# Reordering the split-precision products of the projections and the up-projection

**Profiler page.** How to read it: one execution, slowest core, us unless ns; L and a number is a source line. 1 busy time by engine, 2 the same in 40 slices (tenths; PEclk the granted TensorE clock), 3 DMA queues, 4 the chain that set the end, 5 groups by cost and what they waited for, 6 DMA issues and landing times.

```text
span 306.0 us, 5961 instructions; the slowest of 8 cores (304.1 to 306.0 us)
## 1 busy us (share of the span) xinstructions
PE 298.5 (98%) x2373; PEld 289.0 (94%) x2373; DVE 237.8 (78%) x438; ACT 178.7 (58%) x319; POOL 67.2 (22%) x48
## 2 busy tenths in 40 slices
PE   8999899999989999999999999999999999999996
PEld 6898798889979999999999999999999999999995
DVE  2793878978997975999999999999999975555510
ACT  3784958657476755776675575675675543333310
POOL 1000000000000000747546546546544000000000
PEclk9999999999999999999999999999999999999999
DMA  7986844252544863575565664564565668777300
GB/s 175 346 252 169 200 140 135 73 178 98 154 132 129 247 192 114 155 225 182 196 202 151 199 207 145 202 205 148 199 187 147 185 180 276 203 188 223 102 19 17
DMA packets 16983, 52.61 MB, mean 172 GB/s; under 512 B 1811, under 2 KB 4156, under 8 KB 16956
## 3 DMA queue, kind: packets, MB, share of 16 engines
q1 hardware_dynamic: 16956, 52.23, 56.3%
HBM read 51.16 MB, written 1.06 MB: 171 GB/s over the span
## 4 chain that ended last, share of the span: by engine, by line
PE 93%; DVE 3%; ACT 2%; issue 1%; POOL 0%; DVEq 0%; POOLq 0%
PE psum L510 29%; PE psum L512 28%; PE psum L511 28%; PE psum L641 1%; PE psum L597 1%; PE psum L691 1%; PE psum L618 1%; DVE w_lo L410 1%; PE psum L525 1%; PE psum L557 1%; DVE scratch L1024 1%; ACT w_hi L737 1%; PE psum L554 0%; ACT w_hi L743 0%; ACT u_hi L758 0%
## 5 line engine op out<-in xcount | busy, mean ns | idle before, releaser
L510 PE MATMUL psum<-u_hi,w_hi 128*128 128x258 f32 (+2 forms) x496 | 146.1, 294 | 0.8 <-DVE u_lo L971 0.7
L512 PE MATMUL psum<-u_hi,w_lo 128*128 128x258 f32 (+2 forms) x496 | 142.4, 287 | 0.0
L511 PE MATMUL psum<-u_lo,w_hi 128*128 128x258 f32 (+2 forms) x496 | 142.0, 286 | 0.0
L737 ACT ACTIVATE w_hi<-w_raw 128x1024 fp32r<-128x1024 f32 (+1 forms) x91 | 93.6, 1033 | 33.2 <-PE psum L512 33.2
L410 POOL TENSOR_TENSOR w_lo<-w_raw,w_hi 128x512 fp32r<-128x512 f32 x40 | 66.1, 1673 | 164.9 <-ACT w_hi L737 164.9
L410 DVE TENSOR_TENSOR w_lo<-w_raw,w_hi 128x1024 fp32r<-128x1024 f32 (+1 forms) x71 | 84.1, 1189 | 20.8 <-ACT w_hi L737 20.7
L510 PEld LDWEIGHTS psum<-u_hi,w_hi 128*128 128x128 f32 x496 | 94.7, 191 | 3.5 <-issue 1.3
L511 PEld LDWEIGHTS psum<-u_lo,w_hi 128*128 128x128 f32 x496 | 95.2, 192 | 0.4
L512 PEld LDWEIGHTS psum<-u_hi,w_lo 128*128 128x128 f32 x496 | 94.8, 191 | 0.0
L510 PE MATMUL psum<-g_hi,w_hi 128*128 128x256 f32 (+1 forms) x240 | 67.6, 282 | 1.3 <-DVE w_lo L410 1.3
L512 PE MATMUL psum<-g_hi,w_lo 128*128 128x256 f32 (+1 forms) x240 | 67.2, 280 | 0.0
(11 more groups left out here) (118 smaller groups left out, 197.2 us busy)
## 6 DMA issues: line engine op xcount, KB each, us to landing
w_raw<-w_main SPq DMA_DIRECT2D x68, 512.0 KB, 3.5
w_raw<-w_down SPq DMA_DIRECT2D x16, 448.0 KB, 4.4
w_raw<-w_down SPq DMA_DIRECT2D x8, 512.0 KB, 4.5
x_gains<-x SPq DMA_DIRECT2D x3, 386.0 KB, 8.3
w_raw<-w_main SPq DMA_DIRECT2D x4, 256.0 KB, 7.3
bias<-bias_rows SPq DMA_DIRECT2D x2, 512.0 KB, 8.0
out<-h SPq DMA_DIRECT2D x8, 128.0 KB, 4.3
x_gains<-x SPq DMA_DIRECT2D x1, 390.0 KB, 4.7
```

Source lines behind the costliest of these rows:

```text
L510: pe.matmul(o, hi, a_hi, start=first, stop=False)
L511: pe.matmul(o, hi, a_lo, start=False, stop=False)
L512: return pe.matmul(o, lo, a_hi, start=False, stop=last)
L737: act.activation(w_hi[:, u % SLOTS, 0:n], w_raw[:, u % RAW_SLOTS, 0:n], ACT.Copy).then_inc(w_hi_done, 1)
```

**Starting point.**

| what | value |
|---|---|
| time, median of 3 runs | 308.61 us (308.46 to 323.73) |
| the profiled execution | 308.06 us, its span 306.0 us |
| spans of the 8 cores | 304.1 to 306.0 us |
| TensorE matmul busy | 298.5 us, 98% of the span, 2373 matmuls |
| VectorE / ScalarE / GpSimd busy | 237.8 / 178.7 / 67.2 us |
| chain that ended last | 93% TensorE, 3% VectorE, 2% ScalarE |

**Reference program.**

```python
D_MODEL, SEQ, CONV_WIDTH, D_FF = 1024, 2048, 512, 2816
u = rms_norm(h, norm_mix_g[l])
proj = jnp.einsum('bsd,de->bse', u, w_in[l])            # 2304 columns = 18 tiles of 128
...
h = h + jnp.einsum('bse,ed->bsd', y, w_out[l])
u = rms_norm(h, norm_ffn_g[l])
up = jnp.einsum('bsd,df->bsf', u, w_up[l])              # 5632 columns = 44 tiles of 128
up = causal_dwconv(up, ffn_conv_w[l]) + ffn_conv_b[l]
g, val = up[..., :D_FF], up[..., D_FF:]
h = h + jnp.einsum('bsf,fd->bsd', jax.nn.silu(g) * val, w_down[l])
```

**Change tried.** In a projection half and in an up-projection unit, the matmuls are no longer ordered by k. All high-high matmuls of the unit (or half) come first, then all of high weights with low activations, then all of low weights with high activations. The wait for `w_lo` moves in front of the third group; the first group waits for `w_hi` alone, and for the first unit of a stage for `u_hi` of each k; the second group waits for `u_lo` of each k. The output and down-projections keep their order.

```diff
@@ project(s, half)
-                if half == 0 and s < HALVED:
+                tiles = range(half * KD // 2, (half + 1) * KD // 2)
+                early_half = half == 0 and s < HALVED
+                pe.wait_ge(first_half_hi_done if early_half else w_hi_done, s + 1)
+                for k in tiles:
+                    if s == 0:
+                        pe.wait_ge(x_hi_done, k + 1)
+                    pe.matmul(o, weight(s, k)[0], u_hi[:, k, o0:], start=k == 0, stop=False)
+                for k in tiles:
+                    if s == 0:
+                        pe.wait_ge(x_split, k + 1)
+                    pe.matmul(o, weight(s, k)[0], u_lo[:, k, o0:], start=False, stop=False)
+                if early_half:
                     pe.wait_ge(first_half_split, s + 1)
                 else:
                     pe.wait_ge(*rest_done(s))
-                for k in range(half * KD // 2, (half + 1) * KD // 2):
-                    if s == 0:
-                        pe.wait_ge(x_split, k + 1)
-                    mm = passes(o, *weight(s, k), u_hi[:, k, o0:], u_lo[:, k, o0:], k == 0, k == KD - 1)
+                for k in tiles:
+                    mm = pe.matmul(o, weight(s, k)[1], u_hi[:, k, o0:], start=False, stop=k == KD - 1)
@@ up(n)
-                pe.wait_ge(*rest_done(u))
+                o = psum[:, BANK_OF["up", n], 0:T]
+                pe.wait_ge(w_hi_done, u + 1)
+                for k in range(KD):
+                    if n == 0:
+                        pe.wait_ge(h_hi_done, k + 1)
+                    pe.matmul(o, weight(u, k)[0], u_hi[:, k, 0:T], start=k == 0, stop=False)
                 for k in range(KD):
                     if n == 0:
                         pe.wait_ge(h_split, k + 1)
                     if n == 1 and k == KD // 2:
                         pe.wait_ge(h_square_added, KD)
                         statistic(ST_FFN, mean_model[:, :], square_sum[:, 0:T], T)
-                    mm = passes(psum[:, BANK_OF["up", n], 0:T], *weight(u, k), u_hi[:, k, 0:T], u_lo[:, k, 0:T],
-                                k == 0, k == KD - 1)
+                    pe.matmul(o, weight(u, k)[0], u_lo[:, k, 0:T], start=False, stop=False)
+                pe.wait_ge(*rest_done(u))
+                for k in range(KD):
+                    mm = pe.matmul(o, weight(u, k)[1], u_hi[:, k, 0:T], start=False, stop=k == KD - 1)
```

**Predicted.** The prediction took TensorE's own stream of matmuls as the bound where the change acts. It summed 308.6 + 1.1 = 309.7 us (losses of 0.6 and 0.5 us) and forecast 309.6 us, 308.3 to 311.2 in 8 of 10 cases.

**Outcome.** The kernel needs nearly the same time, 0.4% more.

The changed kernel took 310.1 us (median of 5 runs, 309.79 to 325.65), the kernel before 309.49 us (308.46 to 324.21) in the runs beside it. The ratio is 1.004, with a 95% interval of 1.0023 to 1.0058: slower by 0.7 to 1.8 us, about 1.2 us. The highest times are those of executions in which cores of one die ran longer at a lower clock; the ratio leaves them out. The profiled execution took 310.33 us, its span is 308.3 us (306.0 before).

What follows compares the result with a forecast made beforehand.

Steps and rivals of the forecast that it cites:

- The first projection half: First projection half: 5 matmuls instead of 3 left behind the last low activation, ready at 12.42 us; + 0.6 us.
- The first up-projection unit: First up-projection unit: 17 matmuls behind the last high activation, next unit near 117.9 us instead of 117.41; + 0.5 us.
- the 0.1 us allowed for all of this: First up-projection unit: 0.1 us added to 17 x 0.12 us after the last high activation at 115.73 us.
- The steady units: Units after each stage's first: no matmul or weight load added or removed, so cost unchanged; later low-weight waits gain nothing.
- The rival, a drained pipeline at each added wait: Added waits in 62 units each show 0.1 us of weight load: + 6.8 us, 315.5 us; chance of slower 0.04.

**Why the prediction was right, and what it missed.**

The prediction gave 309.6 us, 308.3 to 311.2, from a loss of 1.1 us on 308.6 us (which adds up to 309.7). Measured were 310.1 us and a loss of about 1.2 us (0.7 to 1.8). That the two losses agree so closely is partly luck: one term was too small by 0.2 us and one of 0.3 us was put at nothing, while about 0.2 us came back elsewhere, and the interval is a whole microsecond wide.

The main cause of the outcome, as predicted: grouping puts more matmuls behind the last activation to arrive in the first projection unit (+0.65 us) and in the first up-projection unit (+0.73 us). With only those two units back in the order by k (the three matmuls of one k before those of the next) and the other 60 grouped, the kernel took 308.72 us beside 308.5 us, ratio 1.0012 (0.9995 to 1.0028), while the whole change had 1.004 (1.0023 to 1.0058); both stage times were as in the kernel before. With only those two units grouped, both losses were there in full: 1.83 us from the last low activation of the first half to the next unit instead of 1.19, and 5.57 us from the first up-projection matmul to the norm statistic in the next unit instead of 4.85.

- The first projection half: predicted +0.6 us, five matmuls behind the last low activation instead of three. Measured 1.83 us instead of 1.18 from that arrival to the next unit, +0.65 us, in every core of every kernel that has this unit grouped and no matmuls added, and never in one that has it by k (there it was 1.19 us or less).
- The first up-projection unit: predicted +0.5 us, 17 matmuls behind the last high activation. The mechanism held (TensorE sat 0.78 us until it came), the size did not: +0.73 us. From that arrival to the next unit it took 2.42 us, and not 17 x 0.12 + 0.1 = 2.14. The first matmul after the wait started 0.05 us after the arrival and cost 0.23 us instead of 0.12, and the low activation of k = 7 came too late: its group of eight took 118.51 - 117.34 = 1.17 us instead of 0.96. The term that was mis-sized is the 0.1 us allowed for all of this; it measured 0.38.
- The steady units "should cost what they cost": not quite. From the statistic in its second unit to the first down-projection matmul the up-projection took 122.85 us in every core with full clock that has it grouped, 122.55 to 122.59 before: +0.30 us, about 7 ns per unit of 24 matmuls. The projections gave back 0.11 us. The starts in the trace show where it sits. Inside a group a matmul starts 119.8 ns after the last one on average, hardly more than the 119.7 ns before. At the step into the low-activation group it is 123 to 124 ns, and into the next unit 123 to 124 (120 before). At the step into the low-weight group, where the wait that the change moved now stands, it is 118 to 119. So the +0.30 us sits mostly at two of the three changes of group, one of which has no wait at all, and not at the moved wait. Why those two steps are longer is not known.
- The rival, a drained pipeline at each added wait (6.8 us), did not occur: at the moved wait the step from one matmul to the next is 118 to 119 ns, no longer than elsewhere.
- Not foreseen: the clock at the start. With the first unit grouped TensorE does less before 13 us, and the cores on record were back at full clock at 15.8 us or later, 11 of 14 at 17.5 or later; by k 11 of 25 were back by 12.5 us. From the last low activation of the first projection half to the first norm statistic the mean of the cores went from 12.04 to 13.02 us, more than the 0.65 us of the two matmuls. The kernel's time shows little of it, since it is set by the slowest of 8 cores, and in the kernel before, too, some core was late (clock back at 17.5 us or later) in at least 15 of 21 executions. On the slowest cores of the two profiles this stretch grew by just 0.65 us. Where three extra matmuls in TensorE's waits kept every core on record from being late, the changed kernel took 308.45 to 308.99 us (5 executions); with a late core, or one not on record, 309.91 to 310.34 us (6), as without the extra matmuls.

The slowest cores' spans differ by more, 2.3 us. 0.82 us of that is the last low activation of the first half, which was ready later in the changed kernel's profiled execution. With the first projection unit by k but the first up-projection unit grouped, and also with only the first two units grouped, it was ready at 12.5 us on average, as before. Without it the stages sum to 0.65 + 0.73 + 0.30 - 0.11 - 0.02 - 0.1 = 1.45 us, inside the measured 0.7 to 1.8.

**What to carry to other kernels.**

In a stage whose inputs still arrive, count the matmuls that stand behind each last arrival: order the work so that what needs the late input is all at the end, and everything else ahead of it. Moving waits later in steady units gains nothing where no wait is seen in the profile; here it cost 0.30 us. With everything grouped but the last k, whose three matmuls came at the end, the first projection half lost nothing (1.18 us from the last arrival to the next unit, as before) and the first up-projection unit lost a third (5.09 us to the statistic in the next unit, between 4.85 before and 5.58 in the whole change), for then the last but one arrival was what counted. When a kernel runs on 8 cores and the slowest sets its time, a remedy for the clock at the start pays only in the executions in which it reaches every core.

**What the runs showed of the hardware.**

With the first projection unit grouped, TensorE stood idle twice in its first half on every core, for 0.2 to 1.4 us each (core 4 of the changed kernel: 0.47 and 0.64 us), where the kernel before had one stretch of 0.2 to 0.85 us; the granted clock of 0.50 lasted to between 15.8 and 19.0 us on the 14 cores on record. With three extra matmuls in the waits the clock was full by 15.0 us on all cores on record in the profiled execution, and over 11 executions 6 of 64 cores came back at 17.5 us or later, instead of 17 of 27 in the changed kernel. The Trainium skill, "TensorE: Matmul & The Clock Gate", section "What's actually happening", says that the throttled state is the default and activity releases it. The two traces agree in that more matmuls went with an earlier full clock.

The record of the granted clock is incomplete: on some cores (4 to 7 of the kernel before) it says 1.00 from the start while the matmuls of 386 columns start 0.32 us apart, which is 386 columns at 1.2 GHz. Check it against the spacing.

At full clock matmuls of 258 columns start 0.1197 to 0.1200 us apart, where 258 / 2.4 GHz is 0.1075. The Trainium skill, same page, section "Wait — 56ns, not 53.3ns?", gives the columns over 2.4 GHz and about 2.5 ns for matmuls back to back, an estimate of 0.110 us by that page; for these fp32r matmuls, each with a weight load of its own, the measurement differs and decides.
